# Hybrid decoder layer on eight cores: the long convolution on eight phases of 16 channels, its squares by ScalarE

## The chip, the cores and the metric

One Trainium2 chip, all eight cores. Each core runs the same program on one of the eight prompt sequences (2048 tokens of 1024 channels) and on 16 of the 128 sample tokens. The metric is the device time of the slowest core, in microseconds (us); for the kernel before it is the median of three runs.

## The reference

One layer of a decoder step, followed by a final norm. Two groups of channels share one input projection; group a holds the long convolution that the change is about.

```python
u = _rmsnorm(h, g_norm)
z = u @ w_in                       # 1024 -> 5 x 1024
v = a_val * jax.nn.sigmoid(a_glu)
v, new_a = _causal_dwconv(v, buf_a, w_dw_a, b_dw_a)      # 31 taps, one filter per channel
v = jax.nn.silu(_layernorm(v, ln_g, ln_b)) * jax.nn.silu(a_gate)
xb, new_b = _causal_dwconv(b_x, buf_b, w_conv_b, b_conv_b)   # 4 taps
yb, h_last = _rglru(xb, h0, w_r, b_r, w_i, b_i, lam)     # gates, then h[t] = a[t] h[t-1] + bx[t]
yb = yb * jax.nn.silu(b_gate)
h = h + jnp.concatenate([v, yb], axis=-1) @ w_out
h = h + (p @ w_pe) * jax.nn.sigmoid(h @ w_pg)
y = _rmsnorm(h, g_final)
```

The layernorm of the convolution's output needs, for each token, the mean over all 1024 channels of the value and of its square.

## The kernel before

The program is written out by hand, engine by engine, with semaphores; nothing reorders it. Channels lie on the partitions in blocks of 128, tokens along the free side in tiles of 512. A slot `u` = 0..31 is one channel block `c = u // 4` and one token tile `nt = u % 4`.

**Ahead of the slots** SyncE loads the prompt in 16 tiles of 128 tokens by 1024 channels (`load_x`, line 1296). A tile holds every fourth token, so that the four tiles of one token tile are its four residues (`xtile`): 128 rows of 4 KB, 16 KB apart in HBM. ScalarE squares and sums each (line 662), GpSimd makes the root (lines 1187 and 1191), VectorE scales (line 892), TensorE transposes (line 426) and VectorE multiplies by the norm's gain (line 901, `uT`). This runs through slots 0 to 2: ScalarE's program has `square_x` of tiles 4 to 7 in slot 0, 8 to 11 in slot 1, 12 to 15 in slot 2, and TensorE's has `bx(u + 1)` behind the transposes of each slot, so `bx(3)` (line 448) stands behind the last tile.

**A slot** has these steps. TensorE: `bx` (the input of group b, line 448), the 4-tap convolution (472), one or two pairs of input projections for group a (`A1_AT` says which), the long convolution `conv_a(i_)` of one unit (481), `stats(i_ - 1)` (486, 487), the gates (494, 495), and the b gate (448). ScalarE: `tanh_glu` (693), `conv_out` (703), the gates' exponentials (711 to 717), `tanh_bg` (728), in every odd slot two square roots (732), each way with a table load, then `bx_copy` (679) and `xb_bias` (686). VectorE: `glu` (925), `conv_half` (932, 934), the recurrence `lru` of two slots back (951, the scan 957, 960, 965), 938 and 943. GpSimd: `taps` (1169), `square_a` (1176), and the casting loads of weights (1158) into a ring of eight buffers, the slot of each from the table `CAST_AT`.

**The long convolution** works on 32 channels at a time with four phases of the token number on the partitions: partition = 32 times phase plus channel, free index = token // 4. The gated values `vch` go to HBM (`write_v`, line 1301) and come back into `vI` in that layout (`spread_v`, line 1310; its HBM side is taken as phase, channel, token: 4 x 32 x 512). Nine matmuls of 512 columns with the nine 128x128 blocks of `T` then give the 31 taps. `T` is built by GpSimd from a table `w2_sb` and a mask, for each of the 32 units. `conv_out` copies the bank to `stage`, VectorE squares it (932) and casts it (934), and TensorE sums both over the channels into two banks with the matrix `blkb`. `gather_cv` (1316) sends `stage` to HBM and `fetch_cv` brings a block back in the layout of all else, as `cvN`. To match, `bx_copy` (679) writes `bxb` in natural token order from a bank in phase order, a step of 4 elements, and `mixB` (965) reads the scan's result the same way.

**After the slots** the mean, the variance, its root and reciprocal (1065, 833, 1072) are made, `spread` (504, 506) carries them to all partitions, and for 32 tiles follow `center` (973), a multiplication on GpSimd (1211), silu on ScalarE (747) and the product with the gate `gated` (980), beside the gate's projection `gate` (513). Then 17 row tiles run through the output projection (538), the embedding (561, 572) and the final norm, with the prompt's rows loaded again and the result stored by SyncE.

```python
            def load_x(t):
                for r in range(4):
                    sp.dma_start(out=xrow[4 * t + r][:], in_=xtile(x_p)[t, r]).then_inc(d_x[4 * t + r], 16)
```

## Time and profile before

| | us |
|---|---|
| median of three runs | 735.45 |
| lowest and highest run | 734.94, 736.65 |
| the profiled execution, its own time | 735.41 |
| its span, core 4, the slowest | 733.9 |
| spans of the eight cores | 726.5 to 733.9 |
| granted TensorE clock, mean of each core | 0.958 to 0.963 |

The span is the time from the first to the last instruction of one core; 1.5 us of the execution lie around it. All rows below are of core 4. "PE" is TensorE's matmuls, "PEld" its weight loads, DVE VectorE, ACT ScalarE, POOL GpSimd, SP SyncE. A name before "<-" is written, those after it are read. The arrow in square brackets names what ended the idle time before an instruction. In the windows' rows DMA share is the mean busy share of the core's 16 DMA engines, so 0.25 is as much as four busy engines.

### The profile page before, as it was taken

How to read it: one execution, taken by the hardware profiler on the slowest of the kernel's cores; microseconds unless marked ns; L12 is line 12 of the kernel's file. 1: busy time of each engine (PE TensorE's matmuls, PEld its weight loads, DVE VectorE, ACT ScalarE, POOL GpSimd, SP SyncE). 2: the span in 40 equal slices, each digit the busy share in tenths (PEclk: the TensorE clock that was granted, in tenths of full speed). 3: DMA queues.
4: the chain of work that ended last, by engine and by line, in shares of the span. 5: the costliest groups of instructions: out<-in, count | busy, mean ns of one | idle time of the engine just before them, and what ended most of it. 6: DMA issues, size and time to landing. Idle time of an engine off the chain costs nothing.

```text
span 733.9 us, 11551 instructions; the slowest of 8 cores (726.5 to 733.9 us)
## 1 busy us (share of the span) xinstructions
PE 645.9 (88%) x3326; PEld 296.6 (40%) x3384; DVE 447.7 (61%) x586; ACT 382.2 (52%) x555; POOL 240.9 (33%) x269
## 2 busy tenths in 40 slices
...
GB/s 190 205 214 0 1 79 80 122 58 115 157 91 161 83 77 190 65 162 105 150 87 161 117 197 100 211 72 59 181 185 80 175 87 116 87 62 86 62 58 61
DMA packets 52284, 83.47 MB, mean 114 GB/s; under 512 B 9760, under 2 KB 31136, under 8 KB 51504
## 3 DMA queue, kind: packets, MB, share of 16 engines
...
q8 instruction: 30, 0.49, 0.3%
q14 instruction: 30, 0.25, 0.1%
...
## 4 chain that ended last, share of the span: by engine, by line
PE 53%; DVE 16%; issue 11%; ACT 9%; DMA 6%; POOL 1%; DVEq 1%; ACTq 0%; POOLq 0%; SPq 0%
PE psg L448 16%; PE psg L538 16%; PE psg L561 8%; PE psg L513 6%; DVE xb L957 6%; DMA ring<-w_in 5%; DVE xb L951 2%; PE psg L572 2%; ACT th L693 2%; DVE mixB L965 2%; PE psg L472 2%; ACT L693 2%; DVE uT L901 2%; ACT bxb L679 1%; PE psg L481 1%
## 5 line engine op out<-in xcount | busy, mean ns | idle before, releaser
L448 PE MATMUL psg<-uT,ring 128*128 128x512 bf16 x999 | 243.2, 391 | 25.7 <-DMA ring<-w_in 11.4
L448 PEld LDWEIGHTS psg<-uT,ring 128*128 128x128 bf16 x1024 | 99.6, 100 | 152.3 <-issue 45.5
L1169 POOL TENSOR_TENSOR T<-maskb,w_sb 128x1152 bf16<-128x1152 bf16 x32 | 69.9, 2185 | 92.2 <-PE psg L481 90.9
L513 PE MATMUL psg<-uT,ring 128*128 128x512 bf16 x256 | 62.1, 399 | 15.3 <-DVE mixA L980 10.8
L1176 POOL TENSOR_TENSOR asq<-aa 128x512 f32<-128x512 f32 x32 | 35.7, 1116 | 121.0 <-ACT aa L717 121.0
L481 PE MATMUL psg<-vI,T 128*128 128x512 bf16 x281 | 66.6, 379 | 0.9 <-DVE th L943 0.5
L561 PE MATMUL psg<-wpg_sb,h1T 128*128 128x512 bf16 (+1 forms) x268 | 61.1, 379 | 2.6 <-ACT h1T L771 2.3
L538 PE MATMUL psg<-wo_sb,mixB 128*128 128x512 bf16 x252 | 60.3, 379 | 0.2
L756 ACT ACTIVATE h<-cvh 128x1024 bf16<-128x1024 f32 (+1 forms) x17 | 17.9, 1056 | 74.5 <-DVE cvh L987 74.5
L925 DVE SCALAR_TENSOR_TENSOR vch<-th,psg 128x512 bf16<-128x512 f32 x32 | 22.0, 686 | 56.9 <-ACT th L693 56.9
L538 PE MATMUL psg<-wo_sb,cvN 128*128 128x512 bf16 x232 | 55.8, 379 | 0.4
L1198 POOL TENSOR_SCALAR sq<-sq 128x2 f32<-128x2 f32 (+1 forms) x9 | 1.7, 191 | 163.9 <-ACT junkp L779 163.9
L957 DVE TENSOR_TENSOR_SCAN xb<-aa,hst,xb 128x512 f32<-128x512 f32 x24 | 50.0, 2083 | 5.8 <-DVE xb L951 5.8
L679 ACT ACTIVATE bxb<-psg 128x512 bf16<-128x512 f32 x32 | 42.3, 1322 | 20.9 <-PE psg L448 20.9
L1211 POOL TENSOR_TENSOR cvN<-cvN,rnat 128x512 f32<-128x512 f32 x32 | 40.8, 1285 | 36.1 <-DVE cvN L973 29.4
L996 DVE SCALAR_TENSOR_TENSOR thp<-thp,psg 128x512 f32<-128x512 f32 (+1 forms) x34 | 23.2, 683 | 45.9 <-PE psg L572 40.4
L932 DVE TENSOR_TENSOR sqh<-stage 128x512 bf16<-128x512 f32 x32 | 47.0, 1469 | 2.2 <-ACT stage L703 1.5
L513 PEld LDWEIGHTS psg<-uT,ring 128*128 128x128 bf16 x256 | 25.2, 102 | 49.7 <-issue 25.4
L481 PEld LDWEIGHTS psg<-vI,T 128*128 128x128 bf16 x288 | 27.5, 97 | 34.0 <-issue 3.0
L711 ACT ACTIVATE asq<-psg,der 128x512 f32<-128x512 f32 x32 | 21.9, 684 | 36.4 <-DVE xb L951 26.6
L987 DVE TENSOR_TENSOR cvh<-psg,cvh 128x512 f32<-128x512 f32 (+1 forms) x34 | 22.7, 686 | 28.8 <-PE psg L538 28.7
L561 PEld LDWEIGHTS psg<-wpg_sb,h1T 128*128 128x128 bf16 (+1 forms) x272 | 26.3, 97 | 34.4 <-issue 3.0
...
## 6 DMA issues: line engine op xcount, KB each, us to landing
...
cvN<-cscr SPq DMA_DIRECT2D x8, 1024.0 KB, 10.8
...
```

The lines of the kernel that those rows point to most:

```text
L448: i = pe.matmul(ps[:], lhsT=w[:, kc * 128:(kc + 1) * 128], rhs=uT[:, kc, nt * TN:(nt + 1) * TN], start=(kc == 0), stop=(kc == 7))
L481: i = pe.matmul(ps[:], lhsT=T[i_ % 2][:, dq, :], rhs=vI[:, g, dq:dq + TN], start=(dq == 0), stop=(dq == 8))
L513: i = pe.matmul(ps[:].rearrange("p (n q) -> p n q", q=128), lhsT=slot_of(32 + c)[:, kc * 128:(kc + 1) * 128], rhs=uT[:, kc, :].rearrange(" ...
L538: i = pe.matmul(ps[:R, :], lhsT=lhs, rhs=wo_sb[:, kc, hf * 512:(hf + 1) * 512], start=(kc == 0), stop=(kc == 15))
L561: i = pe.matmul(ps[:R, :], lhsT=h1T[s % 2][:, kc * 128:kc * 128 + R], rhs=wpg_sb[:, kc, hf * 512:(hf + 1) * 512], start=(kc == 0), stop=(k ...
L679: act.activation(out=nat(bxb[:, o:o + TN]), in_=rq(ps[:]), func=AF.Copy).then_inc(a_bx, 1)
L693: act.activation(out=th[k % 2][:], in_=bank_of[("ag", c, nt)][:], func=AF.Tanh, scale=0.5).then_inc(a_th, 1)
L932: dve.tensor_tensor(out=sq16[:], in0=stage[i_ % 2][:], in1=stage[i_ % 2][:], op=ALU.mult).then_inc(v_sq, 1)
L957: dve.tensor_tensor_scan(out=h[:], data0=aa[u % 2][:], data1=h[:], initial=hst[:, u - 1:u] if nt > 0 else 0.0, op0=ALU.mult, op1=ALU.add). ...
L1169: pool.tensor_tensor(out=T[i_ % 2][:].rearrange("p a (b c) -> p (a b) c", c=32), in0=maskb[:].unsqueeze(1).to_broadcast([128, 36, 32]), in ...
L1176: pool.tensor_tensor(out=a2[u % 2][:], in0=aa[u % 2][:], in1=aa[u % 2][:], op=ALU.mult).then_inc(p_a2, 1)
L1211: pool.tensor_tensor(out=cvN[:, n, :], in0=cvN[:, n, :], in1=rnat[n // 8 % 2][:], op=ALU.mult).then_inc(p_mul, 1)
```

## The change

Five parts, and what each touches:

1. **Phases.** Eight phases of 16 channels in place of four of 32. A unit of 32 channels is two halves of 16; each half takes five matmuls of 256 columns. `T` is 128 x 1280 elements in place of 1152. `w2` comes in eight pieces through two buffers, loaded by GpSimd. `spread_v` and `gather_cv` become two DMAs each, the HBM side 8 x 16 x 256. `bx_copy` writes and `mixB` reads with a step of 8 elements. The statistics take four matmuls of 256 columns, and mean, root and reciprocal are 128x256.
2. **Row tiles.** A token tile has now eight residues. A row tile is two of them: `xblock` gives 2 x 64 rows of 4 KB. The loads of the prologue take it in one DMA; the loads and stores of the last part take it in two DMAs of 64 rows.
3. **Squares.** ScalarE makes the squares from the bank in two halves, behind a wait for the statistics before; the bank is free only after them. VectorE keeps the cast.
4. **The end of the slots.** The root of the variance stands on ScalarE ahead of the last `gate_exp`; VectorE's reciprocal stands right behind `lru(29)`, the last two recurrences stand behind `center(5)` and `center(8)`, and GpSimd loads the sample weights at n = 15, not 7.
5. **Casts.** `CAST_AT` gives two casts to slots with `u % 4 == 1`, not 3.

```diff
-        while _u < 31 and (len(CAST_AT[_u]) >= (2 if _u % 4 == 3 or _u >= 28 else 0 if _u % 4 == 2 else 1) or any(CAST_AT[_u + 1:])):
+        while _u < 31 and (len(CAST_AT[_u]) >= (2 if _u % 4 == 1 or _u >= 28 else 0 if _u % 4 == 2 else 1) or any(CAST_AT[_u + 1:])):
...
-        return ap.rearrange("p (q r) -> p r q", r=4)
+        return ap.rearrange("p (q r) -> p r q", r=NP)
...
-    def xtile(ap):
-        return ap.rearrange("(n i r) d -> n r i d", n=NT, i=128, r=4)
+    def xblock(ap, nt, r):
+        return ap.rearrange("(n i r) d -> n r i d", n=NT, i=TQ, r=NP)[nt, 2 * r:2 * r + 2]
...
-                for dq in range(9):
-                    i = pe.matmul(ps[:], lhsT=T[i_ % 2][:, dq, :], rhs=vI[:, g, dq:dq + TN], start=(dq == 0), stop=(dq == 8))
+                for h in range(2):
+                    for dq in range(DQ):
+                        i = pe.matmul(ps[:, h * HN:(h + 1) * HN], lhsT=T[i_ % 2][:, h, dq, :], rhs=vI[:, g, h, dq:dq + NQ],
+                                      start=(dq == 0), stop=(dq == DQ - 1))
...
-                act.activation(out=stage[i_ % 2][:], in_=bank_of[("cv", i_)][:], func=AF.Identity, scale=0.5,
-                               bias=bdwi_sb[:, i_:i_ + 1]).then_inc(a_cv, 1)
+                for h in range(2):
+                    i = act.activation(out=stage[i_ % 2][:, h * HN:(h + 1) * HN], in_=bank_of[("cv", i_)][:, h * HN:(h + 1) * HN],
+                                       func=AF.Identity, scale=0.5, bias=bdwi_sb[:, 2 * i_ + h:2 * i_ + h + 1])
+                i.then_inc(a_cv, 1)
+                if i_ > 0:
+                    act.wait_ge(e_stat, i_)
+                for h in range(2):
+                    i = act.activation(out=sq16[:, h * HN:(h + 1) * HN], in_=bank_of[("cv", i_)][:, h * HN:(h + 1) * HN],
+                                       func=AF.Square, scale=0.5, bias=bdwi_sb[:, 2 * i_ + h:2 * i_ + h + 1])
+                i.then_inc(a_sq, 1)
...
-                dve.tensor_tensor(out=sq16[:], in0=stage[i_ % 2][:], in1=stage[i_ % 2][:], op=ALU.mult).then_inc(v_sq, 1)
-                dve.wait_ge(v_sq, i_ + 1)
                 dve.tensor_copy(out=cv16[:], in_=stage[i_ % 2][:]).then_inc(v_cv16, 1)
...
-                    sp.dma_start(out=xrow[4 * t + r][:], in_=xtile(x_p)[t, r]).then_inc(d_x[4 * t + r], 16)
+                    sp.dma_start(out=xrow[4 * t + r][:], in_=xblock(x_p, t, r)).then_inc(d_x[4 * t + r], 16)
...
-                sp.dma_start(out=vI[:, g, 8:8 + TN], in_=vscr[c][32 * g:32 * g + 32].rearrange("p r q -> r p q")).then_inc(d_vI[g], 16)
+                for h in range(2):
+                    o = 32 * g + 16 * h
+                    sp.dma_start(out=vI[:, g, h, 4:4 + NQ], in_=vscr[c][o:o + 16].rearrange("p r q -> r p q")).then_inc(d_vI[g], 16)
```

SyncE, the loads at the start of the program and the first of `vI` (`xrow` is a prompt tile, `vI` the convolution's input), before:

```order
L1342 DMA vecs_sb_87<-vecs 128x64
L1296 DMA xrow0_100<-x_p 128x1024
L1296 DMA xrow1_101<-x_p 128x1024
...
L1301 DMA vscr<-vch1_74 128x2048
L1310 DMA vI_72<-vscr 128x1x512 x4
L1316 DMA cscr<-stage0_68 4x32x512
L1310 DMA vI_72<-vscr 128x1x512
```

and now:

```order
L1387 DMA vecs_sb_88<-vecs 128x64
L1331 DMA xrow0_101<-x_p 128x1x1024
L1331 DMA xrow1_102<-x_p 128x1x1024
...
L1336 DMA vscr<-vch1_74 128x2048
L1347 DMA vI_72<-vscr 128x1x256 x8
L1355 DMA cscr<-stage0_68 8x16x256 x2
L1347 DMA vI_72<-vscr 128x1x256 x2
```

The 16 tile loads keep their places; their printed form is now that of the `vI` loads, where the HBM side is not one row to a partition in one step, and the loads of `vI` and the stores of `stage` are twice as many.

ScalarE in slots 9 and 10 (`stage` is the convolution's output, `sqh` its square, `asq`, `thi`, `aa` the gates), before:

```order
L693 ACTIVATE th0_66<-psg2 128x512
L703 ACTIVATE stage1_69<-psg3,bdwi_sb_89 128x512
L711 ACTIVATE asq1_59<-psg4,der_88 128x512
L713 ACTIVATE thi1_61<-psg0,der_88 128x512
L717 ACTIVATE aa1_63<-asq1_59,der_88 128x512
L728 ACTIVATE thg1_65<-psg1 128x512
L732 ACTIVATE asq0_58<-asq0_58 128x512
L732 ACTIVATE asq1_59<-asq1_59 128x512
```

and now:

```order
L711 ACTIVATE th0_66<-psg2 128x512
L721 ACTIVATE stage1_69<-psg3,bdwi_sb_90 128x256 x2
L727 ACTIVATE sqh_70<-psg3,bdwi_sb_90 128x256 x2
L736 ACTIVATE asq1_59<-psg4,der_89 128x512
L738 ACTIVATE thi1_61<-psg0,der_89 128x512
L742 ACTIVATE aa1_63<-asq1_59,der_89 128x512
L753 ACTIVATE thg1_65<-psg1 128x512
L757 ACTIVATE asq0_58<-asq0_58 128x512
L757 ACTIVATE asq1_59<-asq1_59 128x512
```

One instruction between `th` and `asq` has become four, each of half the columns.

VectorE at the end of the slots, before:

```order
L965 SCALAR_TENSOR_TENSOR mixB_44<-xb2_56,th1_67 128x512
L938 SCALAR_TENSOR_TENSOR thi1_61<-thi1_61,xb1_55 128x512
L1072 RECIPROCAL rstd_i_134<-m2_i_133 128x512
L951 SCALAR_TENSOR_TENSOR xb0_54<-thi0_60,asq0_58 128x512
L957 SCALAR_TENSOR_TENSOR xb0_54<-aa0_62,hst_93,xb0_54 128x512
L960 COPY hst_93<-xb0_54 128x1
L965 SCALAR_TENSOR_TENSOR mixB_44<-xb0_54,thg0_64 128x512
L973 TENSOR_TENSOR cvN_45<-cvN_45,pss0 128x512 x2
```

and now:

```order
L987 SCALAR_TENSOR_TENSOR mixB_44<-xb2_56,th1_67 128x512
L1092 RECIPROCAL rstd_i_134<-m2_i_133 128x256
L960 SCALAR_TENSOR_TENSOR thi1_61<-thi1_61,xb1_55 128x512
L995 TENSOR_TENSOR cvN_45<-cvN_45,pss0 128x512 x5
L1003 TENSOR_TENSOR mixA0_137<-psg3,cvN_45 128x512
L995 TENSOR_TENSOR cvN_45<-cvN_45,pss0 128x512
L1003 TENSOR_TENSOR mixA1_138<-psg4,cvN_45 128x512
L973 SCALAR_TENSOR_TENSOR xb0_54<-thi0_60,asq0_58 128x512
```

The reciprocal, half as wide, stands one instruction earlier, and six centerings and two products with the gate stand ahead of the last two recurrences.

## Rows read from the trace of the kernel before

**Rows 1.** The page, part 1: busy time, share and instructions of each engine.
```profile
PE 645.9 (88%) x3326; PEld 296.6 (40%) x3384; DVE 447.7 (61%) x586; ACT 382.2 (52%) x555; POOL 240.9 (33%) x269
```

**Rows 2.** Windows: us, busy by engine (x instructions), granted clock, DMA share, GB/s.
```profile
0.00:89.00 89.00, 61.55 (x337) 28.93 (x342) 44.51 (x59) 41.04 (x67) 27.78 (x61) 0.90 0.54 126
89.00:384.00 295.00, 277.70 (x1442) 126.76 (x1471) 206.97 (x251) 180.62 (x250) 129.71 (x119) 0.99 0.49 111
...
432.00:468.00 36.00, 22.66 (x74) 8.66 (x73) 25.72 (x32) 16.54 (x26) 14.89 (x14) 0.76 0.67 185
...
517.00:734.00 217.00, 198.18 (x1024) 93.75 (x1042) 101.55 (x154) 80.45 (x119) 20.87 (x35) 0.97 0.35 105
```

**Rows 3.** Timeline of SyncE: start us, us, queue, line, out<-in, count.
```profile
1.53 1.87 SPq L1296 DMA_DIRECT2D xrow<-x_p  x4
...
6.44 29.84 SPq L1296 DMA_DIRECT2D xrow<-x_p  x12
...
106.02 2.37 SPq L1310 DMA_DIRECT2D vI<-vscr  x4
```

**Rows 4.** Windows of transfers alone, same columns as rows 2.
```profile
109.00:114.00 5.00, 3.50 (x17) 1.65 (x18) 1.38 (x2) 4.97 (x8) 2.44 (x3) 1.00 0.27 95
145.00:150.00 5.00, 5.00 (x25) 2.27 (x24) 4.71 (x8) 3.46 (x5) 1.23 (x1) 1.00 0.25 58
37.00:42.00 5.00, 2.38 (x22) 1.25 (x20) 4.44 (x5) 1.30 (x3) 5.00 (x9) 1.00 1.00 344
```

**Rows 5.** Timeline of ScalarE: start us, us, line, out<-in, [idle before <-releaser].
```profile
75.27 1.05 ACT L662 ACTIVATE junk<-xrow 128x1024 bf16<-128x1024 f32 x1
...
177.17 0.60 ACT L693 ACTIVATE th<-psg 128x512 f32<-128x512 f32 x1 [2.56 <-PE psg L448]
...
189.77 0.60 ACT L693 ACTIVATE th<-psg 128x512 f32<-128x512 f32 x1
...
199.55 0.60 ACT L693 ACTIVATE th<-psg 128x512 f32<-128x512 f32 x1 [1.53 <-PE psg L448]
```

**Rows 6.** Timeline of TensorE, same columns.
```profile
89.15 1.44 PE L448 MATMUL psg<-uT,ring 128*128 128x512 bf16 x3 [1.25 <-DVE uT L901]
...
453.89 2.72 PE L513 MATMUL psg<-uT,ring 128*128 128x512 bf16 x6 [10.85 <-DVE mixA L980]
```

**Rows 7.** Lines with shapes apart: engine, out<-in, count | busy us, mean ns | idle before.
```profile
L1169 POOL TENSOR_TENSOR T<-maskb,w_sb 128x1152 bf16<-128x1152 bf16 x32 | 69.9, 2185 | 92.2 <-PE psg L481 90.9 <-remote 1.3
L481 PE MATMUL psg<-vI,T 128*128 128x512 bf16 x281 | 66.6, 379 | 0.9 <-DVE th L943 0.5
...
L932 DVE TENSOR_TENSOR sqh<-stage 128x512 bf16<-128x512 f32 x32 | 47.0, 1469 | 2.2 <-ACT stage L703 1.5 <-PE pss L487 0.5
L679 ACT ACTIVATE bxb<-psg 128x512 bf16<-128x512 f32 x32 | 42.3, 1322 | 20.9 <-PE psg L448 20.9
...
L965 DVE SCALAR_TENSOR_TENSOR mixB<-xb,thg 128x512 bf16<-128x512 f32 x30 | 32.7, 1090 | 0.4 <-issue 0.3
...
L686 ACT ACTIVATE xb<-psg,vecs_sb 128x512 f32<-128x512 f32 x32 | 22.2, 692 | 1.0 <-PE psg L472 0.7 <-DVE mixB L965 0.3
...
L703 ACT ACTIVATE stage<-psg,bdwi_sb 128x512 f32<-128x512 f32 x32 | 21.9, 685 | 20.6 <-PE psg L481 18.9 <-DVE sqh L932 1.3 <-issue 0.2
```

**Rows 8.** Waits: engine and line waited for: total us, times, longest us.
```profile
PE psg L448 <- DMA ring<-w_in: 11.4, 7, 4.1
...
PE psg L513 <- DVE mixA L980: 10.8, 1, 10.8
```

**Rows 9.** Timeline of VectorE, same columns as rows 5.
```profile
179.47 2.84 DVE L957 TENSOR_TENSOR_SCAN xb<-aa,hst,xb 128x512 f32<-128x512 f32 x1 [0.24 <-DVE xb L951]
...
411.35 2.60 DVE L932 TENSOR_TENSOR sqh<-stage 128x512 bf16<-128x512 f32 x1
...
437.21 3.35 DVE L1072 RECIPROCAL rstd_i<-m_i 128x512 f32<-128x512 f32 x1 [0.27 <-ACT m_i L833]
...
441.35 1.28 DVE L957 TENSOR_TENSOR_SCAN xb<-aa,hst,xb 128x512 f32<-128x512 f32 x1 [0.24 <-DVE xb L951]
```

More of the change, by code:

```diff
@@ L20 @@
 TN = 512
+HN = TN // 2
+NP = 8
+NQ = SEQ // NP
+TQ = TN // NP
+DQ = 5
 NT = SEQ // TN
@@ L485, in stats @@
                 pe.wait_ge(v_cv16, i_ + 1)
-                pe.matmul(psS[0][:], lhsT=blkb[:], rhs=cv16[:], start=(i_ == 0), stop=(i_ == NU - 1))
-                pe.matmul(psS[1][:], lhsT=blkb[:], rhs=sq16[:], start=(i_ == 0), stop=(i_ == NU - 1)).then_inc(e_stat, 1)
+                pe.wait_ge(a_sq, i_ + 1)
+                for t_, b_ in ((cv16, psS[0]), (sq16, psS[1])):
+                    for h in range(2):
+                        i = pe.matmul(b_[:, 0:NQ], lhsT=blkb[:], rhs=t_[:, h * HN:(h + 1) * HN], start=(i_ == 0 and h == 0),
+                                      stop=(i_ == NU - 1 and h == 1))
+                i.then_inc(e_stat, 1)
             def gates(u):
@@ L1070, in _ @@
                     conv_half(i_)
-            dve.wait_ge(a_std, 1)
-            dve.reciprocal(out=rstd_i[:], in_=m2_i[:]).then_inc(v_rln, 1)
-            lru(NU - 2)
-            center(0)
-            center(1)
-            lru(NU - 1)
-            center(2)
-            center(3)
-            dve.wait_ge(v_stA, 8)
-            dve.tensor_scalar(out=stA[:], in0=stA[:], scalar1=0.5, scalar2=None, op0=ALU.mult).then_inc(v_stA2, 1)
-            for n in range(4, NU + 4):
+            for n in range(NU + 4):
                 if n < NU:
                     center(n)
-                gated(n - 4)
+                if n >= 4:
+                    gated(n - 4)
+                if n == 5:
+                    lru(NU - 2)
+                if n == 8:
+                    lru(NU - 1)
+                    dve.wait_ge(v_stA, 8)
+                    dve.tensor_scalar(out=stA[:], in0=stA[:], scalar1=0.5, scalar2=None, op0=ALU.mult).then_inc(v_stA2, 1)
             for s in range(19):
@@ L1315, in gather_cv @@
                 sp.wait_ge(a_cv, i_ + 1)
-                sp.dma_start(out=cscr[c][32 * g:32 * g + 32].rearrange("p r q -> r p q"), in_=stage[i_ % 2][:]).then_inc(d_ret[i_ % 2], 16)
+                for h in range(2):
+                    o = 32 * g + 16 * h
+                    sp.dma_start(out=cscr[c][o:o + 16].rearrange("p r q -> r p q"), in_=stage[i_ % 2][:, h * HN:(h + 1) * HN]).then_inc(d_ret[i_ % 2], 16)
             def fetch_cv(c):
-                sp.wait_ge(d_ret[0], 32 * (c + 1))
-                sp.wait_ge(d_ret[1], 32 * (c + 1))
+                sp.wait_ge(d_ret[0], 64 * (c + 1))
+                sp.wait_ge(d_ret[1], 64 * (c + 1))
                 if c == 0:
@@ L1330, in load_row @@
                 else:
-                    sp.wait_ge(d_row[b], 32 * (s // NROW))
+                    sp.wait_ge(d_row[b], 64 * (s // NROW))
                 R = rows_of(s)
-                src = xtile(x_p)[s % 4, s // 4] if s < 16 else x_s[:, :]
-                sp.dma_start(out=row(s)[:R], in_=h2v(src)).then_inc(d_row[b], 16)
+                if s < 16:
+                    for k in range(2):
+                        sp.dma_start(out=row(s)[TQ * k:TQ * (k + 1)], in_=h2v(xblock(x_p, s % 4, s // 4)[k])).then_inc(d_row[b], 16)
+                else:
+                    sp.dma_start(out=row(s)[:R], in_=h2v(x_s[:, :])).then_inc(d_row[b], 16)
             def store_row(s):
@@ L1338, in store_row @@
                 sp.wait_ge(v_y, s + 1)
-                dst = xtile(y_p)[s % 4, s // 4] if s < 16 else y_s[:, :]
-                sp.dma_start(out=h2v(dst), in_=row(s)[:R]).then_inc(d_row[s % NROW], 16)
+                if s < 16:
+                    for k in range(2):
+                        sp.dma_start(out=h2v(xblock(y_p, s % 4, s // 4)[k]), in_=row(s)[TQ * k:TQ * (k + 1)]).then_inc(d_row[s % NROW], 16)
+                else:
+                    sp.dma_start(out=h2v(y_s[:, :]), in_=row(s)[:R]).then_inc(d_row[s % NROW], 16)
             sp.dma_start(out=vecs_sb[:].rearrange("p a b -> p (a b)"), in_=vecs).then_inc(d_vecs, 16)
```

149 lines of the change are left out of this document (82 added, 67 removed).

## The prediction

> **What bounds the kernel now.** I read the page first, then windows by stage, then the timelines of single engines. TensorE is busy 88% of the span [rows 1], but the stages differ [rows 2]. Up to 89 us it works 61.6 of 89 us; from 89 to 384 us 277.7 of 295; from 432 to 468 only 22.7 of 36; from 517 on 198 of 217. So the long middle and the last part run near TensorE's limit, while the start and the step from the slots to the last part are set by other things. At the start SyncE has issued all 16 tile loads by 36.3 us [rows 3], and in 37 to 42 us the 16 DMA engines are full at 344 GB/s [rows 4]. ScalarE then needs nothing more from them: it squares the last tile at 75.27 us [rows 5], and `bx(3)`, the first matmul that needs this tile, starts at 89.15 us [rows 6]. That square was not waited for (no idle stands before it), so the loads are hidden.
>
> In the middle `th` (line 693) marks the slots. From 177.17 to 189.77 us are 12.60 us, and ScalarE is not idle before the second; from 189.77 to 199.55 are 9.78 us, with a wait for TensorE [rows 5]. Slots thus alternate between a chain over ScalarE and VectorE (two table loads, two roots, `bx_copy`, the recurrence) and TensorE's own work. The scan in that chain took 2.84 us at 179.47, against 1.28 at 441.35, when GpSimd was not building a `T` [rows 9].
>
> **The change part by part.**
>
> **The tile loads.** This term decides the sum. Each tile is still 524,288 bytes and 128 rows of 4 KB, but its HBM side now begins with a dimension of 2, where it began with 128. The trace of before has loads with a short first dimension: `vI`, 4 x 32 x 512. Four of them are issued together at 106.02 us [rows 3], and while they fly the DMA share is 0.27 at 95 GB/s; when one flies beside a `cscr` store, also with 4 in front, it is 0.25 at 58 GB/s [rows 4]. A quarter of 16 engines is four, and it stays four with four loads in flight, so they all use the same four. The tile loads, with 128 in front, fill all 16 [rows 4]. Read so, a first dimension of 2 gives two engines, the same two for all 16 loads. The Trainium skill has this as a rule ("DMA: Bandwidth & Descriptors", section "Why a DMA increments its semaphore by 16 and not by 1"): a DMA runs on the largest number of engines up to 16 that divides the slowest dimension of both sides, and from SyncE's queue always on the lowest-numbered ones. By that rule the tile loads have two engines too, and the next paragraph's time stands; without it the same time has only the one kind of load of rows 4 behind it.
>
> An engine moved 95 / 4 = 23.8 GB/s in the first of these windows and 344 / 16 = 21.5 in the tile loads. The 16 tiles are 8.39 MB. On two engines at 23.8 that is 176.3 us; I take it because there, as here, few engines share the memory. The loads begin at 1.5 us [rows 3], so the last tile lands at 177.8 us. At 21.5 GB/s it would be 195 us, 18.8 later. On the other side, the rows are 4 KB where those of `vI` are 1 KB; if that saves an eighth, an estimate, it is 157 us, 19.6 earlier. What stands behind the last tile is in program order and unchanged: its square, the root, the scaling, the transposes, `lru(0)`, `uT`, then `bx(3)`, 89.15 - 75.27 = 13.9 us. The first slots' other work fits into the 11.0 us between two tiles, or 44 between two groups of four. So `bx(3)` starts at 177.8 + 13.9 = 191.7 us, **+102.5 us**, with bounds of +83 and +121. TensorE starts slowly there in either kernel: three matmuls in 1.44 us at 89.15, where 25 took 5.0 us at full clock [rows 4, 6].
>
> **The convolution's matmuls.** Nine of 512 columns become ten of 256. At 0.20 us for one of 512 [rows 4] that is 1.8 against 1.0 us, about -0.85 a unit with its weight loads, 27 us over 32 units. Most of it buys nothing: the convolution stands in slots where the chain of ScalarE and VectorE ends last. It counts where a unit stands late in a slot that TensorE bounds, four times in slots 8 to 20: **-3.4**; bounds 0 and -27.
>
> **T.** 1280 elements for 1152 at 2185 ns [rows 7]: +0.24 us each. It stretches the scan beside it, in some 14 of the slower slots: **+3.3**; bounds 0 and +8.
>
> **ScalarE's squares.** One copy of 685 ns [rows 7] becomes four instructions of half the columns. Half of 685 bounds each from below, all of it from above, so +0.7 to +2.1 us a unit; with a fixed part I take +1.1, +36 us of busy time. It is covered where ScalarE waits before `th` or for VectorE's scan (2.56 us at 177.17 [rows 5]); without that cover it would be 35 us. A little will show: **+1**; bounds 0 and +10. What is queued behind the new wait for `e_stat` is the gates' first exponential; the statistics that it waits for are a unit old, so the wait is free.
>
> **VectorE's squares.** 32 x 1469 ns = 47.0 us of busy time go [rows 7]. In the middle VectorE is not what ends last, so nothing follows there. From 384 to 432 us it is: at 411.35 a square took 2.60 us with the casts behind it [rows 9]. **-3**; bounds 0 and -8.
>
> **Transfers of the ring, casts, vI.** TensorE waited 11.4 us in seven waits for weights [rows 8]. `vI` and `cscr` begin with 8 now, so by the reading above they have eight engines and hold none of the weights' shares back as long; SyncE issues twice as many of them at 0.6 us each (2.37 for four [rows 3]), which nothing waits for. The casts one slot earlier or later: **-2**; bounds +4 and -8.
>
> **The step to the last part.** TensorE waits 10.85 us at 453.89 for `mixA` [rows 6, 8]. Ahead of that stand the reciprocal, 3.35 us at 437.21 [rows 9], half as wide now, and two recurrences, which move behind it. The reciprocal saves 1.7 and the recurrences leave the path to the first gates, but return as VectorE work some gates later, and what they release, the ScalarE chain, is then late next. `esel` is twice as large. **-5**; bounds 0 and -9.
>
> **Stride.** `bx_copy` writes 2-byte elements every 16 bytes, where it was every 8; it takes 1322 ns against 692 for a plain copy from a bank [rows 7]. `mixB` reads 4-byte elements every 32 bytes, 1090 ns now [rows 7]. I take **0**: what doubles the time is there already. Last part: row tiles in two DMAs of 64 rows keep 16 engines, TensorE bound [rows 2]: **0**.
>
> **Sum.** -3.4 + 3.3 + 1 - 3 - 2 - 5 = -9.1; with +102.5 it is +93.4. On the profiled execution's 735.41 us (0.04 under the median of 735.45) this gives 828.8, **829 us**.
>
> **The rivals.**
>
> A. *The tile loads stay hidden, and the kernel is faster.* It needs only that the loads are not held to the same two engines: either each takes another pair, or the quarter of rows 4 came from the 1-KB rows of `vI`, not from the dimension in front. The last tile is not touched before 75.27 us, so 8.39 MB in 73.8 us would still do: it decides from 114 GB/s up, which is five engines. For it: only one kind of transfer shows the quarter. Against it: four loads at once still show no fifth engine, and 95 GB/s on a quarter is a full rate for those engines. Time: 735.4 - 9.1 = 726. Chance 0.12; with gains and stretches that just cancel, 0.02 for no change.
>
> B. *The strided writes double as well.* The step leaves each element alone in its 16 bytes. If 1322 becomes 2640 ns, +1.32 us in each of some 14 slower slots, +18: 847 us. The Trainium skill ("SBUF — State Buffer", the table of specifications) says that full bandwidth needs two or more hits in a 16-byte line, which would speak against this change and give that 847; but at 8 bytes, with two hits, the row already shows 1322 against 692 [rows 7], so it bears the threshold out poorly. Chance 0.12.
>
> C. *The loads as forecast, but at 21.5 GB/s an engine or less, with the weights' loads in the same two engines.* 829 + 18.8 = 848 and above; beyond 850 chance 0.05. Quicker engines and all the gains at their bounds give under 803, chance 0.03.
>
> D. *None of the gains comes, since each was off the path.* 735.4 + 102.5 = 838, inside the forecast.
>
> **How the numbers follow.** Forecast with D and most of C: 0.66, at 829. B 0.12, beyond 850 0.05, below 803 0.03, A 0.12, no change 0.02. The range 803 to 850 takes the forecast from -19.6 and another -6 of gains to +18.8, and B at 847; A is 0.12 outside it. Faster by over 0.2% (about what a measurement of this kernel can tell from no change) is A's 0.12, within 0.2% 0.02, slower 0.86.
>
> **What would show it.** In the profile after: the DMA share near 0.13 to 0.2 and some 50 GB/s over the first 175 us; the last square of a tile at about 178 us and `bx(3)` near 192; TensorE idle for most of the time in between. From there on the slower slots still 12.6 to 12.9 us, the strided copy still 1.3 us (B: 2.6), ScalarE some 36 us busier and VectorE 47 us less; the wait of 10.85 us before the gates down to about 5. I am wrong if the last square stands near 75 us (A), or if `bx(3)` is late for another reason than its tile.

## The result

The changed kernel takes 862.46 us (862.29 to 864.94, four runs) against 735.28 us before: a ratio of 1.172, 95% interval 1.168 to 1.177. The forecast was 829 us with a range of 803 to 850, so the direction and its main cause were as forecast and the size was 33 us short. The profiled execution took 864.94 us; its span is 863.4 us, core 5. Some executions of any kernel run slower, with the cores of a die at a lower clock; the ratios and intervals leave them out, the medians do not.

The chain of the work that ended last, in order of time, in the changed kernel, up to slot 3 (start us, us, what; the longest pieces):

```profile
138.18 9.80 SPq L1331
148.03 33.34 DMA xrow<-x_p
186.38 1.22 DVE uT L925
189.01 1.24 DVE xb L979
190.44 1.08 DVE mixB L987
192.91 2.36 DVE uT L925 x2
195.41 3.57 PE psg L458 x8
```

The chain is the tile loads until 181.4 us, then the steps behind the last tile, then `bx(3)` at 195.41 us. Before it was at 89.15 [rows 6]. ScalarE's squares of the tiles show the same (engine, operation, count: duration min/median/max, first and last start, then what ended the idle time):

```profile
L680 ACT ACTIVATE junk<-xrow x16: 1041/1057/1362, 17.1 to 181.5; 128x1024 bf16<-128x1024 f32 x16
...
  DMA xrow<-x_p: 112.2, 14
```

SyncE's timeline (start us, us, queue, line, count) and two windows with the columns of rows 2:

```profile
1.53 21.98 SPq L1331 DMA_DIRECT2D xrow<-x_p  x4
23.55 13.10 SPq L1389 DMA_DIRECT2D wcb_sb<-wcb  x1
...
39.11 118.72 SPq L1331 DMA_DIRECT2D xrow<-x_p  x12
```

```profile
10.00:170.00 160.00, 61.61 (x288) 29.25 (x286) 30.66 (x38) 37.56 (x52) 23.33 (x47) 0.64 0.22 62
205.70:512.10 306.40, 266.49 (x1495) 132.16 (x1491) 194.38 (x220) 226.44 (x322) 130.41 (x121) 0.93 0.47 108
```

```profile
130.00:160.00 30.00, 12.27 (x56) 5.79 (x57) 7.74 (x9) 11.17 (x15) 2.87 (x5) 0.66 0.13 52
```

Issuing the last 12 tiles now holds SyncE for 118.7 us; it took 29.8 [rows 3]. In 130 to 160 us, where nothing but tiles is being loaded, the DMA share is 0.13: two of 16 engines, 52 GB/s, so 26 GB/s each. TensorE works 61.6 of 160 us there.

That is not all. Between `bx(3)` and the last `th`, the same work takes longer too. The last `th` (VectorE's `vch` waits for it) starts at 382.9 us before and 512.1 now:

```profile
L693 ACT ACTIVATE th<-psg x32: 593/597/599, 31.0 to 382.9; 128x512 f32<-128x512 f32 x32
```

```profile
L711 ACT ACTIVATE th<-psg x32: 578/598/602, 67.8 to 512.1; 128x512 f32<-128x512 f32 x32
```

| stretch, us | before | after | moved |
|---|---|---|---|
| start to `bx(3)` | 89.2 | 195.4 | +106.3 |
| `bx(3)` to the last `th` | 293.7 | 316.7 | +22.9 |
| last `th` to the end | 351.0 | 351.3 | +0.3 |
| span | 733.9 | 863.4 | +129.5 |

These are of the slowest core. In the mean of the eight cores the three stretches move by +105.4, +21.9 and 0.0 us.

The lines that changed most, of the changed kernel (columns as in rows 7):

```profile
L697 ACT ACTIVATE bxb<-psg 128x512 bf16<-128x512 f32 x32 | 78.3, 2448 | 28.5 <-PE psg L458 28.5
L1196 POOL TENSOR_TENSOR T<-maskb,w_sb 128x1280 bf16<-128x1280 bf16 x32 | 76.1, 2380 | 83.4 <-PE psg L492 83.3
L973 DVE SCALAR_TENSOR_TENSOR xb<-thi,asq 128x512 f32<-128x512 f32 x32 | 45.4, 1419 | 0.0
L492 PE MATMUL psg<-vI,T 128*128 128x256 bf16 x320 | 40.9, 275 | 2.8 <-DVE thg L965 1.8 <-DVE th L965 1.0
...
L956 DVE CAST cvh<-stage 128x512 bf16<-128x512 f32 x32 | 35.8, 1117 | 2.1 <-ACT stage L721 2.0
L987 DVE SCALAR_TENSOR_TENSOR mixB<-xb,thg 128x512 bf16<-128x512 f32 x30 | 33.1, 1104 | 0.1
...
L727 ACT ACTIVATE sqh<-psg,bdwi_sb 128x256 bf16<-128x256 f32 x64 | 27.2, 489 | 0.0
L721 ACT ACTIVATE stage<-psg,bdwi_sb 128x256 f32<-128x256 f32 x64 | 26.9, 475 | 7.2 <-PE psg L492 7.1
```

`bx_copy` went from 1322 ns [rows 7] to 2448. `mixB`, whose reads also doubled their step, did not (1090 to 1104). A pair of copies and a pair of squares take 2 x 475 + 2 x 489 = 1928 ns where one copy took 685: +1.24 us a unit, +40 us of ScalarE's time. The cast `cvh` took 549 ns a time before, behind the square, and takes 1117 now: VectorE's busy time fell by 24 us, from 447.7 to 423.7, not by 47. The timelines of VectorE show where the cast's time comes from, before and now:

```profile
125.91 0.43 DVE L934 CAST cvh<-stage 128x512 bf16<-128x512 f32 x1
```

```profile
306.78 1.21 DVE L956 CAST cvh<-stage 128x512 bf16<-128x512 f32 x1
```

It takes 0.43 us when GpSimd computes nothing (26 of 32 casts before, seven now). It takes 1.2 us beside GpSimd's `square_a` (20 of 32 now; for the one at 306.78 us `square_a` starts at 306.63) and 1.6 to 2.0 beside `T` (four now). It used to come after the square; now it mostly starts just behind `square_a`.

TensorE also waits where it did not. Its waits on `xbh` (total us, times, longest):

```profile
PE psg L510 <- DVE xbh L937: 38.9, 16, 2.9
```

Before these were 6.4 us in three. What follows such a wait is in TensorE's timeline:

```profile
302.45 0.38 PE L510 MATMUL psg<-xbh,wri 128*128 128x512 bf16 x1 [2.85 <-DVE xbh L937]
302.66 0.38 PE L511 MATMUL psg<-xbh,wri 128*128 128x512 bf16 x1
303.73 5.17 PE L458 MATMUL psg<-uT,ring 128*128 128x512 bf16 x16 [0.68 <-DVE vch L949]
308.73 1.03 PE L482 MATMUL psg<-bxb,diagB 128*128 128x512 bf16 x4
309.60 3.62 PE L458 MATMUL psg<-uT,ring 128*128 128x512 bf16 x16
```

Sixteen matmuls take 5.17 us behind waits of 2.85 and 0.68 us, and 3.62 us a little later. The granted clock is 0.50 from 304 to 306 us, the lower of TensorE's two levels (1.2 GHz), and 1.00 from 308.9 to 313 (2.4 GHz); over the stretch 205.7 to 512.1 it is 0.93, where 89 to 384 had 0.99 [rows 2]. So this wait cost 1.5 us more behind it.

### The profile page after: what moved, and what is told of

It is laid out like the page before. It is cut to its first block, busy times and chain, and to the rows that moved or that the text cites. A ratio compares the mean times of both kernels' runs of the same rounds, so it can differ in the third digit from the quotient of the medians.

```text
span 863.4 us, 12041 instructions; the slowest of 8 cores (853.2 to 863.4 us)
## 1 busy us (share of the span) xinstructions
PE 658.8 (76%) x3496; PEld 317.7 (37%) x3496; DVE 423.7 (49%) x554; ACT 450.3 (52%) x653; POOL 248.0 (29%) x276
## 3 DMA queue, kind: packets, MB, share of 16 engines
q0 software_dynamic: 11056, 20.14, 14.6%
## 4 chain that ended last, share of the span: by engine, by line
PE 54%; SPq 17%; DVE 9%; ACT 7%; issue 6%; DMA 5%; POOL 1%; DVEq 0%; ACTq 0%; POOLq 0%
PE psg L458 19%; SPq L1331 15%; PE psg L556 14%; PE psg L579 6%; PE psg L531 5%; DMA xrow<-x_p 4%; PE psg L492 3%; PE psg L482 2%; DVE xb L973 2%; ACT xb L704 2%; DVE xb L979 2%; PE psg L590 2%; SPq L1389 2%; ACT L711 1%; PE pss L501 1%
## 5 line engine op out<-in xcount | busy, mean ns | idle before, releaser
L458 PE MATMUL psg<-uT,ring 128*128 128x512 bf16 x1024 | 268.7, 418 | 13.4 <-DVE uT L925 6.4
L458 PEld LDWEIGHTS psg<-uT,ring 128*128 128x128 bf16 x1024 | 105.1, 106 | 160.5 <-issue 71.3
L1196 POOL TENSOR_TENSOR T<-maskb,w_sb 128x1280 bf16<-128x1280 bf16 x32 | 76.1, 2380 | 83.4 <-PE psg L492 83.3
L436 PE MATMUL psg<-identb,xn 128*128 128x128 bf16 x128 | 15.0, 298 | 104.6 <-DVE xn L916 104.6
L697 ACT ACTIVATE bxb<-psg 128x512 bf16<-128x512 f32 x32 | 78.3, 2448 | 28.5 <-PE psg L458 28.5
L680 ACT ACTIVATE junk<-xrow 128x1024 bf16<-128x1024 f32 x16 | 17.2, 1075 | 112.2 <-DMA xrow<-x_p 112.2
L949 DVE SCALAR_TENSOR_TENSOR vch<-th,psg 128x512 bf16<-128x512 f32 x32 | 21.9, 686 | 106.8 <-ACT th L711 106.7
L531 PE MATMUL psg<-uT,ring 128*128 128x512 bf16 x256 | 61.0, 393 | 12.6 <-DVE cvN L1003 6.6
L937 DVE CAST xbh<-xb 128x512 bf16<-128x512 f32 x32 | 24.0, 750 | 87.5 <-ACT xb L704 87.5
L510 PE MATMUL psg<-xbh,wri 128*128 128x512 bf16 x32 | 13.7, 427 | 46.0 <-DVE xbh L937 38.9
L973 DVE SCALAR_TENSOR_TENSOR xb<-thi,asq 128x512 f32<-128x512 f32 x32 | 45.4, 1419 | 0.0
L492 PE MATMUL psg<-vI,T 128*128 128x256 bf16 x320 | 40.9, 275 | 2.8 <-DVE thg L965 1.8
```

The lines of the kernel that those rows point to most:

```text
L436: i = pe.transpose(out=b16(ps)[:, kc * 128:(kc + 1) * 128], in_=xn16[k % 8][:, kc * 128:(kc + 1) * 128], identity=identb[:])
L458: i = pe.matmul(ps[:], lhsT=w[:, kc * 128:(kc + 1) * 128], rhs=uT[:, kc, nt * TN:(nt + 1) * TN], start=(kc == 0), stop=(kc == 7))
L492: i = pe.matmul(ps[:, h * HN:(h + 1) * HN], lhsT=T[i_ % 2][:, h, dq, :], rhs=vI[:, g, h, dq:dq + NQ], start=(dq == 0), stop=(dq == DQ - 1))
L531: i = pe.matmul(ps[:].rearrange("p (n q) -> p n q", q=128), lhsT=slot_of(32 + c)[:, kc * 128:(kc + 1) * 128], rhs=uT[:, kc, :].rearrange(" ...
L697: act.activation(out=nat(bxb[:, o:o + TN]), in_=rq(ps[:]), func=AF.Copy).then_inc(a_bx, 1)
L973: dve.scalar_tensor_tensor(out=h[:], in0=thi[u % 2][:], scalar=0.5, in1=a2[u % 2][:], op0=ALU.mult, op1=ALU.mult).then_inc(v_b2, 1)
```

## The experiments

Stretches are of the profiled execution's slowest core, ratios are to the kernel before, in runs taken beside it. All of e1 to e3, e5 to e7, e9 to e12, e15 and e16 load the tiles in DMAs of 64 rows. e2 and e7 leave the reordering of tokens in `bx_copy` out; e5 and e9 put the tokens of `bxb`, and e4, e13 and e14 the rows of a tile, in another order than the computation needs. e1, e3, e6, e8, e10, e11, e12, e15 and e16 compute everything.

The two columns on the right are the means of the same stretches over the eight cores of that execution. Before, e4, e13 and e14 run the same program behind `bx(3)`; their means lie 1.9 us apart in the middle and 0.6 in the last stretch, while single cores of one execution lie up to 14 us apart in the middle (e5, e6). So differences of the middle are read from the means, and not below 2 us.

| run | median us | ratio (95% interval) | copy ns | `bx(3)` at | to last `th` | to the end | mean, to last `th` | mean, to the end |
|---|---|---|---|---|---|---|---|---|
| before | 735.28 | 1 | 1322 | 89.2 | 293.7 | 351.0 | 290.6 | 349.9 |
| changed | 862.46 | 1.172 (1.168 to 1.177) | 2448 | 195.4 | 316.7 | 351.3 | 312.5 | 349.9 |
| e1 64-row loads | 758.87 | 1.031 (1.027 to 1.035) | 2447 | 90.8 | 312.2 | 351.2 | 311.6 | 349.5 |
| e2 and plain copy | 729.30 | 0.991 (0.987 to 0.994) | 594 | 91.3 | 291.8 | 344.3 | 288.1 | 344.4 |
| e3 as e1, square on VectorE | 756.55 | 1.029 (1.025 to 1.032) | 2454 | 90.1 | 311.2 | 352.4 | 307.6 | 352.3 |
| e4 before, first dimension 2 | 841.40 | 1.144 (1.139 to 1.149) | 1323 | 196.9 | 292.2 | 349.4 | 289.0 | 349.6 |
| e5 as e1, step of 4 | 747.48 | 1.013 (1.006 to 1.019) | 1320 | 91.3 | 305.7 | 342.8 | 299.0 | 346.2 |
| e6 as e1, step on the bank's side | 733.40 | 0.995 (0.992 to 0.998) | 596 | 91.1 | 297.6 | 344.3 | 288.8 | 343.9 |
| e7 as e2, square on VectorE | 728.63 | 0.988 (0.983 to 0.993) | 593 | 90.5 | 288.5 | 347.6 | 283.8 | 348.1 |
| e8 before, step on the bank's side | 733.79 | 0.996 (0.994 to 0.998) | 592 | 89.1 | 291.2 | 349.5 | 287.7 | 349.5 |
| e9 as e5, square on VectorE | 743.11 | 1.008 (1.005 to 1.012) | 1321 | 92.2 | 301.0 | 350.2 | 292.5 | 352.4 |
| e10 as e6, square on VectorE | 729.57 | 0.990 (0.987 to 0.993) | 594 | 91.3 | 283.8 | 350.5 | 283.4 | 349.3 |
| e11 as e6, old end order | 729.14 | 0.991 (0.988 to 0.994) | 596 | 90.9 | 291.5 | 342.6 | 288.4 | 343.4 |
| e12 as e6, old casts | 732.01 | 0.994 (0.992 to 0.997) | 596 | 89.1 | 294.5 | 346.5 | 289.5 | 346.0 |
| e13 before, first dimension 4 | 765.81 | 1.042 (1.040 to 1.045) | 1321 | 121.5 | 293.5 | 349.0 | 289.0 | 349.7 |
| e14 before, first dimension 8 | 743.63 | 1.013 (1.008 to 1.018) | 1321 | 98.8 | 294.0 | 349.5 | 290.9 | 349.3 |
| e15 as e1, convolution twice | 753.31 | 1.025 (1.022 to 1.027) | 2455 | 92.2 | 307.8 | 352.0 | 306.9 | 351.3 |
| e16 as e6, squares split by unit | 720.21 | 0.979 (0.976 to 0.981) | 596 | 90.2 | 283.1 | 346.9 | 281.9 | 345.2 |

### The tile loads: e1, e4, e13, e14

e1, the changed kernel:

```diff
-                    sp.dma_start(out=xrow[4 * t + r][:], in_=xblock(x_p, t, r)).then_inc(d_x[4 * t + r], 16)
+                    for k in range(2):
+                        sp.dma_start(out=xrow[4 * t + r][TQ * k:TQ * (k + 1)], in_=xblock(x_p, t, r)[k]).then_inc(d_x[4 * t + r], 16)
```

(with the two waits on `d_x` at 32)

> The changed kernel with each row tile loaded in two DMAs of 64 rows (first dimension 64, not 2). If the loads of the prologue are held to two engines and that alone makes bx(3) late, bx(3) starts near 89 us again and the time falls by 106 us (195.4 - 89.15) to 756. If the tile loads are slow for another reason (16 KB or 32 KB between rows, more commands for SyncE), 64 rows in a DMA change little and the time stays over 840.

`bx(3)` is back at 90.8 us and the time at 758.87, 103.6 less. The same bytes go from the same addresses into the same rows; only the first dimension of the DMAs and their number are others.

e4 does the one part alone in the kernel before; e13 and e14 are the same with `a=4` and `a=8`:

```diff
-                    sp.dma_start(out=xrow[4 * t + r][:], in_=xtile(x_p)[t, r]).then_inc(d_x[4 * t + r], 16)
+                    sp.dma_start(out=xrow[4 * t + r][:], in_=xk(x_p, t, r)).then_inc(d_x[4 * t + r], 16)
...
+    def xk(ap, nt, r):
+        return ap.rearrange("(n i a r) d -> n r a i d", n=NT, a=2, r=4)[nt, r]
```

> The kernel before with nothing changed but the HBM side of the 16 tile loads: 2 x 64 x 1024 in place of 128 x 1024 (a tile's rows come in another order, even ones first, so tokens are permuted; no work is left out). If the first dimension sets the engines, two of them carry all 16 loads: last square near 181 us, 735 + 106 = 841. If the slow loads come from something else in the change, this stays at 735.

> The kernel before with the HBM side of the tile loads 4 x 32 x 1024 (rows of a tile in another order). If the first dimension is the number of engines, four carry 8.39 MB; at the rate an engine had with two (8.39 MB in 179.8 us, 23.3 GB/s) that is 90 us, the last square near 92 us, 17 later than before: 735 + 17 = 752. If two engines were reached by another rule than the dimension, the time is 735 or stays over 800.

> The same with 8 x 16 x 1024. Eight engines would need 45 us, which is below the 73.8 us that are hidden, so the time is 735 within 4, while the first tiles land twice as late as in the kernel before (up to 4 slower).

e4 gave 841.4, what was expected, with `bx(3)` at 196.9. With 4 it is at 121.5 (expected about 106) and the time 765.8 (expected 752); with 8 it is at 98.8 (expected 89 to 93) and the time 743.6 (expected 735 to 739). The order of the three, 2, 4, 8, is that of the engines; the sizes for 4 and 8 were underestimated. The windows of e13 show a cause:

```profile
60.00:70.00 10.00, 4.68 (x17) 1.94 (x18) 6.58 (x7) 2.41 (x4) 6.86 (x11) 0.50 0.78 149
70.00:80.00 10.00, 9.95 (x47) 4.42 (x47) 2.44 (x4) 4.67 (x7) 1.48 (x4) 0.86 0.27 86
80.00:90.00 10.00, 3.40 (x30) 2.23 (x28) 2.57 (x4) 3.27 (x6) 1.46 (x4) 0.83 0.27 106
90.00:100.00 10.00, 6.71 (x22) 2.57 (x21) 5.17 (x6) 3.56 (x5) 1.42 (x1) 0.50 0.26 105
```

Alone, four engines move 105 GB/s, again 26 each. But from 60 to 70 us the share is 0.78: weights and tables, loaded by GpSimd, are in flight with the tiles. That they hold up the tiles' own four engines is inferred from the sum: ScalarE squared the last tile at 107.7 us, though at 26 GB/s an engine the bytes alone are 80 us. In e14, with eight in front, the share is 0.51 at 211 GB/s from 67 to 69 us, with the last tiles in flight and GpSimd's last loads issued 18 us before: eight engines, 26 each.

### The copy's step: e2, e5, e6, e8

e2 writes `out=bxb[:, o:o + TN], in_=ps[:]`; e5 takes `r=4` in both views; e6 turns the loop:

```diff
-                act.activation(out=nat(bxb[:, o:o + TN]), in_=rq(ps[:]), func=AF.Copy).then_inc(a_bx, 1)
+                act.activation(out=bxb[:, o:o + TN].rearrange("p (q r) -> p q r", r=NP), in_=ps[:].rearrange("p (r q) -> p q r", r=NP), func=AF.Copy).then_inc(a_bx, 1)
```

> As e1_split_loads, with bx_copy written without a step, in the order of the bank (the tokens of bxb are then in another order; that reordering is left out). The copy falls from 2.45 to about 0.7 us. If the doubled copy is what stretched the slots (12.60 us between odd and even th became 14.1), the 14 slower slots give back at least 1.5 us each and some of the others too: 756 - 25 = 731. If it was the squares on ScalarE, under 8 us come back: 748 or more.

> As e1_split_loads, with bx_copy written at a step of 4 elements (8 bytes) as in the kernel before, over the bank of eight phases (the tokens of bxb are then in another order). The copy should take 1.32 us again. If the doubling from 1.32 to 2.45 us is what the middle lost, the time falls from 758.9 by about 20 to 739 or less. If the loss was in the squares, the casts or T, it stays over 750.

> As e1_split_loads, with the same reordering by bx_copy, but the loop the other way round: written without a step, read from the bank with a step of 64 elements (256 bytes). Nothing is left out. If only writes into SBUF pay for the step, the copy takes 0.6 to 0.7 us and the time is that of e2_split_plain_copy, 729. If reads of the bank pay too, it takes 1.3 us or more: 740 or more.

> The kernel before with bx_copy written without a step and read from the bank with a step of 128 elements. Nothing is left out. If reads of the bank are free of the price, the copy falls from 1322 to about 650 ns; it is in the chain of the slower slots, once in each of 14 pairs, so up to 9 faster: 726. If bank reads pay as much, 735.

The copy takes 594 ns written without a step, 1320 at 8 bytes, 2447 at 16, and 596 where the step is on the bank's side, 256 bytes. So in this copy it is the write that pays. e2 came to 729.3 (expected 731). e5 came to 747.5, where 739 or less was expected: by the medians the doubling alone is 11.4 us of the 23.6 that e1 has over before. By the ratios (1.031 to 1.013) it is 13.5 us, with a wide interval for e5 (1.006 to 1.019); by the means of the cores it is 12.6 us in the middle and 3.3 in the last stretch. To the last `th`, e5, with a copy as long as before's, still takes 12 us more than before on the slowest core and 8.4 in the mean. e6, the full computation, is at 0.995 and the copy as quick as in e2. e8, the kernel before with the loop turned, gains 0.4%, 3 us, where up to 9 was expected. The line in e6:

```profile
L697 ACT ACTIVATE bxb<-psg 128x512 bf16<-128x512 f32 x32 | 19.1, 596 | 24.3 <-PE psg L458 24.3
```

### The squares: e3, e7, e9, e10, e16

```diff
-                for h in range(2):
-                    i = act.activation(out=sq16[:, h * HN:(h + 1) * HN], in_=bank_of[("cv", i_)][:, h * HN:(h + 1) * HN],
-                                       func=AF.Square, scale=0.5, bias=bdwi_sb[:, 2 * i_ + h:2 * i_ + h + 1])
-                i.then_inc(a_sq, 1)
...
+                dve.tensor_tensor(out=sq16[:], in0=stage[i_ % 2][:], in1=stage[i_ % 2][:], op=ALU.mult).then_inc(a_sq, 1)
```

> As e1_split_loads, with the square again one VectorE instruction from stage and the bank freed after the copy. If ScalarE's added instructions (2 x 489 ns a unit) lie on the path, the time falls by up to 14 x 1 us: about 745 against 756. If VectorE is the later of the two once it has squares and casts again, the time stays at 756 or rises by up to 10.

> As e2_split_plain_copy, with the square on VectorE again as in e3_split_dve_square. With ScalarE relieved of the long copy the move of the squares can show: if ScalarE still sets the slots, VectorE's square makes it up to 10 faster (720); if VectorE sets them, it is 5 to 15 slower (734 to 744); if neither, 729 within 2.

> As e5_step_4_copy, with the square on VectorE. e5 still had 13.0 us in the slower slots (12.6 before) and waits of 37 us of TensorE for xbh. If ScalarE's squares (2 x 485 ns, and 475 x 2 for 685) delay bx_copy and xb_bias there, those waits shrink and the time falls from 747 to about 735. If the shorter convolution alone brings TensorE early to its gates, they stay and the time is 744 or more.

> The changed kernel with loads of 64 rows, bx_copy read from the bank with the step, and the square on VectorE. Nothing is left out. e7 was within 1 us of e2, so by the same rule this is within 2 us of e6_step_on_bank_side, about 0.991 to 0.996 of the kernel before. If the squares' place matters, it shows here as over 3 us.

e3 is within 2.3 us of e1 and e7 within 0.7 of e2, so as a whole the place of the squares matters little there. e9 is 4.4 under e5 by the medians, where 12 was expected if ScalarE's length were the cause, but their intervals lie over each other (1.008 and 1.013), so no gain in time is shown. e10 is 3.8 under e6, with intervals that just overlap. The stretches say more. In the means of the eight cores the middle is shorter in all four pairs with the squares on VectorE (4.0 in e3 against e1, 4.3, 6.5 and 5.4 in e7, e9 and e10 against e2, e5 and e6) and the last stretch is longer by nearly as much (2.8, 3.7, 6.2 and 5.4). TensorE's waits for `xbh` fall with it, from 37.4 us in e5 to 18.9 in e9. e16 takes each engine where it was better: VectorE up to unit 24, ScalarE from 25.

> As e10_best_of_parts (64-row loads, step on the bank's side, squares on VectorE), with the squares of units 25 to 31 on ScalarE. From the last th to the end e10 took 350.5 us and e6, with all squares on ScalarE, 344.3; up to there e10 was the quicker by 13.6. If the squares cost VectorE only in the last slots and ScalarE only in the middle, both gains add: about 6 us under e10, 0.982 of the kernel before. If the two stretches only pass the same wait to and fro, it stays at 0.990.

Expected was 0.982 if the two effects are separate, and 0.979 (0.976 to 0.981) was measured, the quickest kernel of all, 14.6 us under the kernel before in the same session. The last stretch is 346.9 (mean 345.2, e10 349.3), and the middle 283.1 (mean 281.9).

### The end order and the casts: e11, e12

> As e6_step_on_bank_side, with VectorE's end of the slots as in the kernel before: reciprocal after the loop, lru(30) and lru(31) ahead of the first products. The wait of TensorE for mixA was 10.8 us before and is 4.3 in e6. If the new order is what saved it, this is 4 to 6 us slower than e6; if the narrower reciprocal did, it is within 2.

> As e6_step_on_bank_side, with the casts' table of the kernel before (two casts in slots with u % 4 == 3). TensorE waits 13.8 us for weights in e6. If the new table serves the shorter slots, the old one costs 2 to 6 us; if the table is no matter, within 2.

e11 puts the reciprocal behind the loop again and `lru(30)`, `lru(31)` ahead of the first products; e12 is `_u % 4 == 3` in the casts' rule. The wait for `mixA` went back up in e11:

```profile
PE psg L531 <- DVE mixA L1003: 9.9, 1, 9.9
```

It is 4.3 us in e6. Yet e11 is not slower than e6 (0.991 against 0.995), and its last stretch is 342.6 against 344.3 (means 343.4 and 343.9): the shorter wait buys no time. That the recurrences which the new order puts off cost as much later would explain it; no run shows it. e12 is at 0.994, the same as e6.

### Where the middle's other part comes from: e15

```diff
-                for h in range(2):
+                for h in (0, 1, 0, 1):
                     for dq in range(DQ):
```

> e1_split_loads with every matmul of the convolution done twice into the same bank (10 more of 256 columns a unit, 35 us of TensorE in all; the result is the same). If TensorE's waits of 2.9 us for xbh and the lower clock behind them (16 matmuls in 5.17 us at 303.73 in the changed kernel, 3.62 at full clock) are what the shorter convolution ran into, the added work fills the waits, the matmuls behind them are quick again and the time stays at 759 within 6. If TensorE's own work still set those slots, it rises by 20 or more.

With 320 matmuls more than e1 the kernel is not slower but 5.6 us faster: 753.3 against 758.9, 1.025 (1.022 to 1.027) against 1.031 (1.027 to 1.035). The two were run in different sessions and their intervals touch; no run of e15 is over 754.18 us and none of e1 under 755.95. Where TensorE's own work still set the slots, 20 us more were expected. In its profile:

```profile
PE psg L510 <- DVE xbh L937: 12.0, 9, 2.9
```

```profile
89.00:384.00 295.00, 272.16 (x1704) 150.45 (x1705) 184.90 (x215) 219.45 (x313) 129.83 (x119) 0.98 0.47 106
```

The waits for `xbh` fell from 38.9 to 12.0 us and the granted clock of this window rose to 0.98; e1 has 0.93 there. One slot's inputs in e15, at the place where the changed kernel had 5.17 us for 16 matmuls:

```profile
195.93 0.38 PE L510 MATMUL psg<-xbh,wri 128*128 128x512 bf16 x1
196.14 0.38 PE L511 MATMUL psg<-xbh,wri 128*128 128x512 bf16 x1
197.88 3.61 PE L458 MATMUL psg<-uT,ring 128*128 128x512 bf16 x16 [1.36 <-DVE vch L949]
```

From slot 10 on, six of e15's ten quicker slots take 9.8 to 10.1 us; before it was five of ten, and in e1 one. So TensorE's own work no longer set these slots. The convolution had become short enough that TensorE came to its gates ahead of `xbh`, waited, and was slower behind the wait. In the mean of the cores that cost some 4.7 us of the middle (311.6 against 306.9). It goes with the long copy: with the quick one, the squares on VectorE and the new layout, e10's middle is 283.4 against 287.7 in e8, which has the quick copy and the old layout.

## Why the prediction was wrong, step by step

**The tile loads** were right in mechanism and nearly in size: +106.3 us for +102.5. The two errors in it cancel, which is luck. The engines ran at 26 GB/s and not 23.8, which is 160 us for 8.39 MB, near the quick end of the range; and the last landing was at 181.4 us, 20 us later than that. Weights and tables share the two engines, which the forecast's sum priced at nothing (rival C names it). From 82.5 to 92.3 us the share is 0.13 and SyncE issues a tile in 9.8 us; from 92.4 to 105 it is 0.43 and the next tile takes 12.75. The 13.9 us behind the last square held: 195.41 - 181.51 = 13.9. e1 and e4 show the term from both sides, 103.6 less and 106 more. The rule of the Trainium skill ("DMA: Bandwidth & Descriptors", "Why a DMA increments its semaphore by 16 and not by 1") is borne out at 2, 4 and 8: the share is 0.13 with 2 in front, 0.26 with 4 and 0.51 with 8. Rival A is excluded.

**The stride** is the step that failed: "I take 0: what doubles the time is there already." The copy went from 1322 to 2448 ns, so rival B, given 0.12, happened. Its price was about right: +1.13 us in 14 slots is 15.8, against 829 + 18 = 847 in the forecast, and e1 against e5 shows 11.4 us by the medians and 12.6 + 3.3 by the means. So the term of 0 was 11 to 16 us. The range held B alone at 847, but not B with the gains of -9.1 missing, which is what came. The argument against it took the 1322 ns as the whole penalty of a strided write. A plain copy from the bank in the kernel before, `xb_bias`, took 692 ns with 4-byte results; e2 shows the same copy at 594, so 8 bytes cost 0.73 us and 16 bytes 1.85. The price grows with the step. The Trainium skill ("SBUF — State Buffer", "Specifications (TRN2)", the row on cachelines) asks for two or more hits in a 16-byte line for full bandwidth; the measurement agrees for 16 bytes, one element to a line, but already 8 bytes, two to a line, are far from the plain copy. For VectorE's reads of `mixB`, 16 to 32 bytes between 4-byte elements, nothing changed.

**The convolution's matmuls**, -3.4, were not to be had while the copy was slow, which is the second step that failed. TensorE does save: 320 matmuls of 256 columns are busy 40.9 us for 66.6 [rows 7]. But the waits for `xbh`, 38.9 us where they were 6.4, and the granted clock of 0.93 took it back. The forecast held the slots that TensorE set at 9.8 us; at 302.02 to 313.37 us such a slot took 11.35:

```profile
302.02 0.60 ACT L711 ACTIVATE th<-psg 128x512 f32<-128x512 f32 x1
...
309.05 2.45 ACT L697 ACTIVATE bxb<-psg 128x512 bf16<-128x512 f32 x1 [1.13 <-PE psg L458]
311.00 0.93 ACT L704 ACTIVATE xb<-psg,vecs_sb 128x512 f32<-128x512 f32 x1
313.37 0.60 ACT L711 ACTIVATE th<-psg 128x512 f32<-128x512 f32 x1 [1.44 <-PE psg L458]
```

The slower slots took 14.1 where they took 12.6. The middle moved by 22.9 against a forecast of about -1. In the means of the cores the 21.9 us are 12.6 of the doubled copy (e5 to e1), 6.5 of the squares on ScalarE (e9 to e5) and 1.9, within the scatter, of all the rest (before to e9); the last 0.9 is the changed kernel against e1.

**ScalarE's squares**: busy +1.24 us a unit for the +1.1 taken; in the middle they cost 4 to 6.5 us for the +1 of the forecast, within its bound of +10.

**VectorE's squares**: -3 was of the right kind and too small, 3 to 6 us of the last stretch (343.9 in e6 and 349.3 in e10, means). Together the two terms, -2 in the forecast, come to about nothing in time. That the busy time fell by 24 and not 47 us was missed: the cast now runs beside GpSimd's `square_a`.

**T**: 2380 ns for 2185, +0.2 us as taken. No run changes its length alone, so its +3.3 is neither shown nor refuted.

**The ring and the casts**, -2: the old table costs nothing (e12). **The step to the last part**, -5: the wait fell by 5 us as forecast (10.85 to 6.0), but that is worth nothing in time (e11). With VectorE's squares the last stretch was forecast at -8. With a copy of the old length it is -8.2 on the slowest core of e5, but -3.7 in the mean; with the long copy nothing is left of it (e1, 349.5 for 349.9).

So of the 33 us that the forecast was short, about 3 to 4 are the tiles and 11 to 16 the strided copy. The rest is the -9.1 of gains, which as a whole did not come, with a few us lost in their place. The copy's time roughly fits the 14 slots that the prediction counts: 15.8 us from e5 to e1 and 10.2 from e2 to e5, where the mean middle moves by 12.6 and 10.9.

What stays open: e9 has its copy and squares as before and differs only in the phases, the loads' number, the end and the casts. It takes 7 us more than before to the last `th` on the slowest core, but 1.9 in the mean, and 2.5 more in the last stretch, where -5 was forecast. The longer `T`, the 18.9 us of waits for `xbh`, the clock behind them and the new end order are in it; their shares were not separated.
